# Normalised tokens in two half tensors, and eight more raw weight slots in the first one's room

### What is the reference?

```python
h = rms_norm(x, mix_norm)                          # 1024 tokens x 1024
a_b, a_c, a_u, q, k, v, f, c_val, c_gate, g_a, g_b, g_c = split(h @ w_in)
y_a = (a_b * causal_conv3(a_c * a_u)) @ w_out_a
y_b = forgetting_attention(q, k, v, log_sigmoid(f + b_forget)) @ w_out_b
u   = causal_conv31(c_val * sigmoid(c_gate)) + conv_c_bias
y_c = silu(layer_norm(u)) @ w_out_c
x = x + (sigmoid(g_a) * y_a + sigmoid(g_b) * y_b + sigmoid(g_c) * y_c) @ w_o
mem_n = rms_norm(mem, mem_norm)
x = x + cross_attention(rms_norm(x, xattn_norm), mem_n) @ w_xo
g, u = split(rms_norm(x, ffn_norm) @ w_gate_up)
x = x + (silu(g) * u) @ w_down
out = rms_norm(x, final_norm)
```

### What was edited?

`h_t` becomes two tensors, `h_a` (tokens 0 to 511) and `h_b` (512 to 1023). The room of `h_a` holds, once the last values are computed, eight raw slots (`raw_early`, `raw_mid`) from tile 75 on; four of them (`raw_early`) end at tile 117, where `mem_t` takes their room. The other buffers that lay under `h_t` are placed anew. `raw_more` opens at tile 107 in place of 98; the gates' and merge's buffers are no longer slots (`k_x` and `pt_x` lie there); `raw_late` and `raw_last` open at tile 151. That gives 5 slots up to tile 74, 13 from 75, 17 from 107, 13 from 117 and 17 from 151. The loads of the memory tokens and the residual stand after tile 113. The copy of the memory tokens into `mem_t` waits for the split of the last tile in `raw_early`.

```diff
@@ -110,7 +110,12 @@
 RAW, SPLIT = 5, 6
 AHEAD = SPLIT - 1
 
-RAW_STAGES = ((0, RAW), (T_OB + 9, 4), (T_O + 16, 4), (T_XV + 22, 4))
+R_ALWAYS, R_EARLY, R_MID, R_MORE, R_LATE, R_LAST = range(6)
+N_MID, N_MORE, N_MEM_T, N_LATE = T_GB + 10, T_OB + 18, T_O + 4, T_FF + 14
+
+RAW_ROOMS = ((R_ALWAYS, 0, RAW, 0, T_END), (R_EARLY, RAW, 4, N_MID, N_MEM_T), (R_MID, RAW + 4, 4, N_MID, T_END),
+             (R_MORE, RAW + 8, 4, N_MORE, T_END), (R_LATE, RAW, 2, N_LATE, T_END), (R_LAST, RAW + 2, 2, N_LATE, T_END))
+RAW_SLOTS = RAW + 12
 
 B_MEM = TB
 B_X1, B_X2, B_OUT = B_MEM + MB, B_MEM + MB + 1, B_MEM + MB + 2
@@ -129,19 +134,22 @@
 
 def raw_ring():
 
-    slots, before, last = [], [], {}
+    slots, places, before, last = [], [], [], {}
     for n in range(T_END):
-        count = sum(c for start, c in RAW_STAGES if n >= start)
-        i = min(range(count), key=lambda s: (last.get(s, -1), s))
+        open_now = {s0 + i: (room, i) for room, s0, count, start, end in RAW_ROOMS if start <= n < end
+                    for i in range(count)}
+        i = min(open_now, key=lambda s: (last.get(s, -1), s))
         slots.append(i)
+        places.append(open_now[i])
         before.append(last.get(i))
         last[i] = n
-    return slots, before
-
-
-RAW_SLOT, RAW_BEFORE = raw_ring()
-RAW_SLOTS = sum(c for _, c in RAW_STAGES)
+    return slots, places, before
+
+
+RAW_SLOT, RAW_PLACE, RAW_BEFORE = raw_ring()
 RAW_USES = [RAW_SLOT[:n + 1].count(RAW_SLOT[n]) for n in range(T_END)]
+
+LAST_EARLY = max(n for n in range(T_END) if RAW_PLACE[n][0] == R_EARLY)
 
 
 def raw_slot(n):
@@ -191,27 +199,26 @@
 
         with ExitStack() as s1:
             with ExitStack() as s8:
-                raw_k = sb("raw_k", [P, 2, T], scope=s8)
-            k_x = sb("k_x", [P, XH, 2, N_MEM], R32, scope=s1)
-            with ExitStack() as s5:
-                mem_in = sb("mem_in", [P, MB, D], scope=s5)
-            v_x = sb("v_x", [P, MB, 2, XW], R32, scope=s1)
-            q_x = sb("q_x", [P, 2, XH, P], R32, scope=s1)
+                raw_early = sb("raw_early", [P, 4, T], scope=s8)
+            with ExitStack() as s7:
+                raw_late = sb("raw_late", [P, 2, T], scope=s7)
+                ff_t = sb("ff_t", [P, 2, 4, 2, P], R32, scope=s7)
+            mem_t = sb("mem_t", [P, KD, 2, N_MEM], R32, scope=s1)
+            raw_mid = sb("raw_mid", [P, 4, T], scope=s1)
+        h_a = sb("h_a", [P, KD, 2, HALF], R32)
+        with ExitStack() as s5:
             with ExitStack() as s9:
                 gate_a = sb("gate_a", [P, D], scope=s9)
                 u_sq = sb("u_sq", [P, KD, P], scope=s9)
-            prob_x = sb("prob_x", [P, XH, N_MEM], scope=s1)
-            pt_x = sb("pt_x", [P, 2, XH * MB, P], R32, scope=s1)
-            o_x = sb("o_x", [P, 2, XH, P], R32, scope=s1)
-            n_t = sb("n_t", [P, KD, 2, P], R32, scope=s1)
-            xn2 = sb("xn2", [P, D], scope=s1)
-            with ExitStack() as s6:
-                z_t = sb("z_t", [P, KD, 2, P], R32, scope=s6)
-            with ExitStack() as s7:
-                ff_t = sb("ff_t", [P, 2, 4, 2, P], R32, scope=s7)
-                raw_m = sb("raw_m", [P, 2, T], scope=s7)
-            mem_t = sb("mem_t", [P, KD, 2, N_MEM], R32, scope=s1)
-        h_t = sb("h_t", [P, KD, 2, T], R32)
+                z_t = sb("z_t", [P, KD, 2, P], R32, scope=s9)
+                mem_in = sb("mem_in", [P, MB, D], scope=s9)
+            prob_x = sb("prob_x", [P, XH, N_MEM], scope=s5)
+            q_x = sb("q_x", [P, 2, XH, P], R32, scope=s5)
+            xn2 = sb("xn2", [P, D], scope=s5)
+            o_x = sb("o_x", [P, 2, XH, P], R32, scope=s5)
+            v_x = sb("v_x", [P, MB, 2, XW], R32, scope=s5)
+            n_t = sb("n_t", [P, KD, 2, P], R32, scope=s5)
+        h_b = sb("h_b", [P, KD, 2, HALF], R32)
 
 
         with ExitStack() as s3:
@@ -221,6 +228,11 @@
             v_t = sb("v_t", [P, T], scope=s0)
             kk = sb("kk", [P, 2, T], R32, scope=s0)
         row = sb("row", [P, D])
+        with ExitStack() as s6:
+            k_x = sb("k_x", [P, XH, 2, N_MEM], R32, scope=s6)
+            pt_x = sb("pt_x", [P, 2, XH * MB, P], R32, scope=s6)
+        with ExitStack() as s11:
+            raw_last = sb("raw_last", [P, 2, T], scope=s11)
         gate = [sb(f"gate{g}", [P, D]) for g in range(2)]
         with ExitStack() as s2:
             merged = sb("merged", [P, D], scope=s2)
@@ -240,9 +252,8 @@
         prob = sb("prob", [P, 2, T])
         c_st = pt[0:NH, 0, :, :].rearrange("p j t -> p (j t)").rearrange("p (s t) -> p s t", s=2)
         c_rows = nc.dram_tensor("c_rows", (NH, 2, T), F32, kind="Internal").ap()
-        raw_slots = [w_raw[:, i, :] for i in range(RAW)] + [raw_more[:, i, :] for i in range(4)]
-        raw_slots += [gate[0][:, :], gate[1][:, :], merged[:, :], part[:, :]]
-        raw_slots += [t[:, i, :] for t in (raw_k, raw_m) for i in range(2)]
+        rooms = {R_ALWAYS: w_raw, R_EARLY: raw_early, R_MID: raw_mid, R_MORE: raw_more,
+                 R_LATE: raw_late, R_LAST: raw_last}
         u_flat = u_acc[:, :, :].rearrange("p k t -> p (k t)")
         row_2 = u_flat
         gate.append(gate_a)
@@ -293,16 +304,17 @@
             return (w_lo_p, POOL_TILES[n + 1]) if by_pool(n) else (w_lo_v, n + 1 - POOL_TILES[n + 1])
 
         def raw(n):
-            return raw_slots[raw_slot(n)]
+            room, i = RAW_PLACE[n]
+            return rooms[room][:, i, :]
 
         def load_tile(sp, n):
             if RAW_BEFORE[n] is not None:
                 sp.wait_ge(*split_ready(RAW_BEFORE[n]))
-            if n == RAW_STAGES[1][0]:
+            if n == N_MID:
+                sp.wait_ge(gemm_done, T_V[PAIRS - 1] + 1)
+            if n == N_MORE:
                 sp.wait_ge(pv_done, PAIRS)
-            if n == RAW_STAGES[2][0]:
-                sp.wait_ge(m_trans, 2)
-            if n == RAW_STAGES[3][0]:
+            if n == N_LATE:
                 sp.wait_ge(gemm_done, T_XV + KD // 2)
             sp.dma_start(raw(n), wt[TILE_AT[n]]).then_inc(w_loaded[raw_slot(n)], 16)
 
@@ -414,7 +426,7 @@
             return [t[:, k, s, c] for s in (HI, LO)]
 
         def own(k):
-            return block(h_t, k, slice(OWN, T))
+            return block(h_b, k, slice(HALF - P, HALF))
 
 
         def norm_square(act, b, src, junk):
@@ -446,7 +458,7 @@
             v.tensor_tensor(dst, src, hi.bitcast(F32), ALU.subtract).then_inc(done, 1)
 
         def window(b, s):
-            return h_t[:, :, s, b * P:(b + 1) * P]
+            return (h_a, h_b)[b * P // HALF][:, :, s, b * P % HALF:b * P % HALF + P]
 
         def head(h):
             return slice(h * DH, (h + 1) * DH)
@@ -470,7 +482,7 @@
                     tiles += 1
             for n in range(tiles, T_END):
                 load_tile(sp, n)
-                if n == T_OC + 4:
+                if n == T_O:
                     sp.wait_ge(gemm_done, T_GA + KD)
                     for b in range(MB):
                         sp.dma_start(mem_in[:, b, :], mem[b * P:(b + 1) * P, :]).then_inc(mem_in_done, 16)
@@ -568,13 +580,15 @@
                 transposes(pe, psum[2 + b % 2], xn[:, b % 2, :], KD).then_inc(n_trans, 1)
 
             def window_half(i, kd, s):
-                return h_t[:, kd, s, i * HALF:(i + 1) * HALF]
+                return (h_a, h_b)[i][:, kd, s, :]
 
             def first_products(n, ps, i):
 
                 cols = slice(i * 2 * P, (i + 1) * 2 * P)
                 pe.wait_ge(n_lo, 2 * i + 2)
-                return column_products(pe, n, [ps[:, cols]], lambda _, kd, s: h_t[:, kd, s, cols])
+                part_of = (h_a, h_b)[i // 2]
+                there = slice(i % 2 * 2 * P, (i % 2 + 1) * 2 * P)
+                return column_products(pe, n, [ps[:, cols]], lambda _, kd, s: part_of[:, kd, s, there])
 
             def first_keys(i):
                 return first_products(T_K[0], psum[0], i)
@@ -601,7 +615,7 @@
                 transposes(pe, psum[1], v_t, TB).then_inc(v_trans, 1)
 
             def last_tokens(n, o, tokens):
-                two_part_products(pe, n, o, lambda kd: h_t[:, kd, :, T - tokens:], tokens)
+                two_part_products(pe, n, o, lambda kd: h_b[:, kd, :, HALF - tokens:], tokens)
 
             def branch_c(e):
                 for i, o in enumerate(halves(psum[3])):
@@ -1051,6 +1065,7 @@
 
             def memory_hi(b):
                 act.wait_ge(n_trans, B_MEM + b + 1)
+                act.wait_ge(*split_ready(LAST_EARLY))
                 rounded(act, mem_t[:, :, HI, b * P:(b + 1) * P], by_block(psum[3]), n_hi)
 
             def memory_square(b):
```

### What does the profiler show before the change?

One profiled execution on the slowest core, in us unless ns is written; L12 is line 12 of the kernel. 1 busy time (PEld: TensorE's weight loads), 2 busy tenths in 40 slices (PEclk: granted clock), 3 DMA queues, 4 the chain that ended last, 5 costly groups with the idle time before them and its releaser, 6 DMA issues.

```text
span 631.8 us, 8761 instructions; the slowest of 8 cores (623.4 to 631.8 us)
## 1 busy us (share of the span) xinstructions
PE 596.9 (94%) x3378; PEld 510.9 (81%) x3378; DVE 503.2 (80%) x793; ACT 344.5 (55%) x433; POOL 33.8 (5%) x61
## 2 busy tenths in 40 slices
PE   4899999999999999999999999799678999999996
PEld 2798988889989889889898887687567977888884
DVE  2662996985995986949949989779779777999995
ACT  5654752524443425325434257658486766877784
POOL 2320110100000100100001000000000000000000
PEclk9999999999999999999999999899779998999999
DMA  8903541612722603315116058799999988999950
GB/s 254 288 2 100 152 161 43 204 56 80 254 69 65 203 34 105 130 33 185 55 65 201 34 148 270 265 284 334 325 331 299 333 274 267 323 338 323 314 200 33
DMA packets 33420, 117.42 MB, mean 186 GB/s; under 512 B 4625, under 2 KB 4785, under 8 KB 33362
## 3 DMA queue, kind: packets, MB, share of 16 engines
q1 hardware_dynamic: 31104, 112.74, 54.8%
q0 software_dynamic: 2128, 3.96, 2.3%
q10 hardware_dynamic: 146, 0.16, 0.2%
HBM read 116.16 MB, written 0.66 MB: 185 GB/s over the span
## 4 chain that ended last, share of the span: by engine, by line
PE 72%; DVE 13%; DMA 9%; ACT 3%; issue 2%; SPq 0%; DVEq 0%; ACTq 0%
PE ps L344 28%; PE ps L377 17%; PE ps L361 10%; DMA w_raw<-wt 9%; PE ps L358 6%; PE ps L436 5%; DVE w_lo L322 5%; PE ps L653 3%; PE ps L638 2%; DVE u_acc L1230 1%; DVE u_odd L1230 1%; ACT w_hi L317 1%; DVE nmax L1319 1%; PE ps L560 1%; PE ps L826 1%
## 5 line engine op out<-in xcount | busy, mean ns | idle before, releaser
L344 PE MATMUL ps<-h_t,w_hi 128*128 128x512 f32 (+1 forms) x608 | 178.5, 379 | 2.4 <-DVE h_t L446 2.4
L322 DVE TENSOR_TENSOR w_lo<-w_raw,w_hi 128x1024 fp32r<-128x1024 f32 x135 | 162.4, 1218 | 18.4 <-ACT w_hi L317 17.9
L317 ACT ACTIVATE w_hi<-w_raw 128x1024 fp32r<-128x1024 f32 x138 | 143.8, 1055 | 54.8 <-DMA w_raw<-wt 28.8
L344 PEld LDWEIGHTS ps<-h_t,w_hi 128*128 128x128 f32 x608 | 111.4, 194 | 23.5 <-DVE h_t L446 2.8
L344 PE MATMUL ps<-h_t,w_lo 128*128 128x512 f32 (+1 forms) x304 | 114.3, 376 | 0.0
L361 PE MATMUL ps<-h_t,w_hi 128*128 128x256 f32 (+2 forms) x384 | 91.7, 317 | 0.0
L344 PEld LDWEIGHTS ps<-h_t,w_lo 128*128 128x128 f32 x304 | 58.7, 193 | 11.0
L358 PE MATMUL ps<-h_t,w_lo 128*128 128x128 f32 (+2 forms) x384 | 65.1, 251 | 0.0
L358 PEld LDWEIGHTS ps<-h_t,w_lo 128*128 128x128 f32 x384 | 60.9, 188 | 0.0
L361 PEld LDWEIGHTS ps<-h_t,w_hi 128*128 128x128 f32 x384 | 58.8, 192 | 0.0
L377 PE MATMUL ps<-w_hi,n_t 128*128 128x512 f32 x176 | 57.7, 399 | 0.0
(11 more groups left out here) (219 smaller groups left out, 986.3 us busy)
## 6 DMA issues: line engine op xcount, KB each, us to landing
w_raw<-wt SPq DMA_DIRECT2D x138, 512.0 KB, 5.4
raw_more<-wt SPq DMA_DIRECT2D x32, 512.0 KB, 11.5
gate<-wt SPq DMA_DIRECT2D x10, 512.0 KB, 11.1
xin<-x SPq DMA_DIRECT2D x8, 512.0 KB, 12.1
raw_k<-wt SPq DMA_DIRECT2D x7, 512.0 KB, 8.4
raw_m<-wt SPq DMA_DIRECT2D x6, 512.0 KB, 10.1
row<-rows POOLq DMA_DIRECT2D x5, 512.0 KB, 8.4
merged<-wt SPq DMA_DIRECT2D x5, 512.0 KB, 12.2
```

The costliest lines, as they stand in the source:

```text
L317: act.activation(weights(n)[HI], raw(n), ACT.Copy).then_inc(w_hi_done, 1)
L322: eng.tensor_tensor(lo, raw(n), hi.bitcast(F32), ALU.subtract).then_inc(w_lo_p if by_pool(n) else w_lo_v, 1)
L344: last = pe.matmul(o, w[a][:, kd * P:(kd + 1) * P], moving(i, kd, b), start=(kd == 0 and a == b), stop=(kd == KD - 1 and a == LO))
```

### How fast was the old version?

| | |
|---|---|
| time, median of 3 runs | 633.21 us (631.96 to 634.29) |
| the profiled execution's own time | 633.61 us |
| its span on the slowest core | 631.8 us |
| TensorE busy | 596.9 us (94%) |
| VectorE busy | 503.2 us (80%) |
| ScalarE busy | 344.5 us (55%) |
| moved from and to HBM over the span | 185 GB/s |
| DMA in the chain that ended last | 9% |

### What happened to the run time?

Change in run time: -1.5%.

| | before | after |
|---|---|---|
| time, median | 633.15 us (631.96 to 634.29, 4 runs) | 624.07 us (623.34 to 626.12, 4 runs) |
| ratio after to before | | 0.9852 (95% interval 0.9828 to 0.9877) |
| span of the slowest core in the profiled execution | 631.8 us | 621.8 us |
| mean busy share and rate of the transfers, 370 to 410 us, eight cores | 0.84, 262 GB/s | 0.99, 308 GB/s |

The kernel is 9.1 us faster by the medians, and 9.4 us by the ratio. Ratios leave out executions in which one die ran at a lower clock; where a ratio stands, it decides and not the median beside it. The page of after (the slowest core is core 2): span, busy time of two engines, and the slices.

What follows compares the result with a forecast made beforehand. The prediction took the weight-load stream to be what work waits for up to about 460 us, with loads held by full slots. Its sum was 633.2 - 6 - 1 = 626.2 us; it predicted 626 us, range 620 to 631 us.

Steps and rivals of the forecast that it cites:

- The first step: Before about 370 us, load of tile 74 and all later ones wait for VectorE's split of tile 69; idle time stays.
- The term of 6.0 us: From 370 us to transfer saturation by 440 us, unused transfer time can be won: 1.0 + 2.0 + 3.0 = 6.0 us.
- The step that this is passed on nearly whole: Later work waits for the load stream up to about 460 us, so the 6.0 us won reach it nearly whole.
- the strongest rival: VectorE's backlog of splits, merges and memory norms, not arrivals, sets the starved stretch's end; the time would be 632.5 us.
- The term of 1 us for the loads of memory tokens and residual: These three loads (1.5 MB, 4.6 us) move behind four more weight tiles; perhaps 1 us of the starved stretch goes.
- That nothing is given back behind 532 us: From 532 us TensorE is continuous, so nothing more is won and nothing given back.
- The one new wait: Memory values wait behind the last early slot's split; this should be met already.

### Why was the prediction right?

The forecast was 626 us by 6 us of unused transfer time and 1 us for moved loads; the kernel took 624.07 us from 633.15, ratio 0.9852. Main cause: weight loads were held back by full raw slots while the transfers had room, and the eight slots from tile 75 on let eight loads go out at once. With only these slots kept shut until tile 98 the kernel took 633.2 us, ratio 0.9986 (0.9962 to 1.0010): the gain is gone. The mechanism was the forecast one; both terms of the sum came out short, so that the gain was 9 us and not 7.

- **The first step, that load 74 and all behind it wait for VectorE's split of tile 69, so that the idle time up to about 370 us stays, held.** After the change the eight cores still moved 52 GB/s in 360 to 370 us (58 before). With the slots opened at tile 74, nothing else changed, they moved 196 GB/s there, and the time was 619.5 us, ratio 0.9779 to the kernel before.
- **The term of 6.0 us, read as 1.0 + 2.0 + 3.0 us of DMA share left unused in 370 to 410 us, fits these 40 us, in part by luck, and ends too early.** The mean rate of the eight cores there rose from 262 to 308 GB/s, which is 46 x 40 = 1.84 MB, or 5.9 us at 314 GB/s. But the three figures are of one core, and they leave out the slice from 380 to 390 us, which had 1.1 us unused by the same reading. With it the sum is 7.1 us on that core; the mean share of the eight cores, 0.838, gives 6.5 us. With the slots but without the move of the memory loads the kernel took 627.6 us, ratio 0.9913, 5.5 us less than before; that includes what lies behind 410 us, in the next bullet. The slice left out (core 1 of the kernel before; the last two figures are the DMA share and GB/s):

```profile
380.00:390.00 10.00, 10.00 (x52) 7.87 (x49) 8.59 (x11) 7.92 (x11) 0.00 (x0) 1.00 0.89 309
```

- **One thing was not in the forecast: the transfers had room behind 410 us too, though their busy share looked full.** From 410 to 430 us the eight cores moved 326 GB/s in place of 298, at a share of 1.00 in place of 0.97. That is 28 x 20 = 0.56 MB, or 1.7 us at 327 GB/s. The three kernels with the early burst moved 324 to 327 GB/s there, the three without it 293 to 298; those open their next slots only at 412 to 423 us, by core. From 430 to 460 us all six moved 325 to 330 GB/s. Why a share of 0.97 moves 9% less than one of 1.00 stays open. The Trainium skill, Perfetto Trace Analysis, section "Identifying the Most-Contended Engine", advises to judge transfers by HBM utilization and not by occupancy; the trace agrees, as the share rose by 3% there and the rate by 9%. The Trainium skill, HBM Reference, section "Specifications (TRN2)", gives about 358 GB/s for each core; the 327 GB/s measured here with all eight cores loading are below that.
- **The step that this is passed on nearly whole held.** From 340 to 460 us the eight cores moved 30.53 MB in place of 28.15, which is 7.3 us at 327 GB/s. Gate sums and merges came 4.6, 6.5 and 6.1 us earlier in turn, and the work behind the stretch 8.4 us. Opening the slots one tile earlier still gave 4.6 us more, so the strongest rival, VectorE's own backlog (632.5 us), was not what ended this stretch.
- **The term of 1 us for the loads of memory tokens and residual was mis-sized.** Put back, they cost 3.5 us (627.6 against 624.07 us); moved alone in the kernel before they gained nothing (ratio 1.0006, 0.9983 to 1.0029). What the move does is seen: VectorE splits tiles up to 113 ahead of the merge of the third branch's first half, and with the 1.5 MB standing ahead of tile 110 that merge came 3.5 us later. In the mean span of all cores the move is worth 2.0 us with the slots (621.8 against 619.8); without them it is 0.7 us (628.2 to 627.5), no more than the scatter of single executions (625.8 to 628.6). The rest of the 3.5 us lies in how far the slowest core falls behind the mean, 4.1 us with the loads put back and 2.8 us after the change (means over the executions), and the cause of that was not settled.
- **That nothing is given back behind 532 us held.** From VectorE's first gating operation of the feed-forward to the last residual sum every core took 81.2 us, before and after. What varied lies just ahead of it: from cross-attention's norm factor to that operation cores took 36.0, 37.6 or 39.1 us, before and after alike, and a spell of lower TensorE clock makes the difference: before the change the granted clock in 500 to 535 us was 0.90 on the core that took 39.1 us, 0.95 on the one that took 37.6 us and 1.00 on the six others (more in the last section). The slowest core after the change has one.
- **The one new wait, that of the memory values for the last early slot's split, ends nothing:** ScalarE's wait for the memory values (3.0 us on the slowest core, in 455 to 480 us) is put down to TensorE's transposes, as before (3.2 us, in 465 to 490 us).

### What carries over to other kernels?

Ahead of a stretch that is limited by transfers, look for transfer time left unused, on all cores and by the rate as well as the busy share, and for the wait that keeps it so. The worth of a deeper buffer here was that time and not its number of slots, as one tile's earlier opening of the same eight slots gave half as much again (4.6 us on top of 9.1). A queue that issues in order is held by its oldest wait (here eight loads stood behind that of tile 74 until 368.4 us in the mean of the cores, and went out at 362.1 us once it had a slot), so a new buffer must begin with the tile that stands first in that queue. And place bulk loads that are needed late behind the weights that are needed next; what that is worth can depend on the buffer, so undo the parts one at a time.

### What did the runs show of the hardware that was not expected?

TensorE's clock fell in the middle of cross-attention on some cores and not on others, in the same instructions. Windows of the kernel after, core 2 and then core 7 (TensorE clock is the third figure from the end):

```profile
505.00:510.00 5.00, 4.11 (x22) 3.10 (x21) 4.24 (x6) 3.12 (x6) 0.00 (x0) 1.00 0.96 310
...
512.00:514.00 2.00, 2.00 (x7) 1.61 (x7) 0.65 (x2) 1.33 (x2) 0.00 (x0) 0.50 0.56 150
514.00:516.00 2.00, 2.00 (x8) 1.57 (x7) 1.00 (x1) 0.86 (x1) 0.00 (x0) 0.69 0.99 277
```

```profile
505.00:510.00 5.00, 4.11 (x24) 3.11 (x22) 3.87 (x6) 3.51 (x6) 0.00 (x0) 1.00 0.93 320
510.00:515.00 5.00, 5.00 (x32) 4.51 (x33) 2.97 (x4) 2.62 (x4) 0.00 (x0) 1.00 0.39 137
```

Both cores have TensorE idle for 0.89 us (4.11 of 5 us busy) in 505 to 510 us. On core 2 the granted clock then is 0.50, the lower of the two levels (1.2 in place of 2.4 GHz), and core 7 keeps 1.00. From the norm factor to the last residual sum core 2 needs 118.8 us and core 7 117.2 us. Cores took 117.2, 118.7 or 120.3 us, so a spell costs about 1.55 or 3.1 us. In the profiled execution with the memory loads put back seven of eight cores had a spell (mean 119.3 us), after the change four (118.0 us), and before it two (117.8 us). The time is that of the slowest core, so such spells can move it. That they are what puts the slowest core further behind with the memory loads put back is not shown: with the slots opened at tile 74 five cores had a spell (118.4 us), and there the slowest core lies only 2.5 us behind the mean of the cores (over its executions).
